# Expert stages with a first gather in four pieces and a third arena tile; both mixers with a new instruction order

## The edit

The early reads and the tile places (`aside`): three arena tiles instead of two in each expert stage, the first with a wait of its own (`even y22` in the even mixer, for the third pair's state product), the third at `odd av3` in the odd one; the second router's tile moves from the arena to the constants. The ring's order for the last twelve tiles of the second expert stage is shifted accordingly. In the expert stages the first gather is done in four pieces, two before the first gate tile and one behind each of the first two; the gathered rows lie where the features were, and the feature transposes move into the overflow path. In the even mixer the buffers are moved (the decays overwrite `LD`, the products `AA`), the first pair's preparation comes ahead of the last two mixes, the other pairs' preparation begins two steps earlier, and each operand has a signal of its own. In the odd mixer `turn(0)` comes behind `query_key(1, 0)` and `states(3)`, and `outputs(2)` ahead of `query_key(1, 2)`.

```diff
@@ Kernel.__init__
-                order, turn = [1, 3, 4, 2, 0, 5, 1, 2, 0, 4, 5, 3], 0
+                order, turn = [2, 0, 1, 3, 4, 5, 2, 0, 1, 4, 5, 3], 0
@@ aside
-                for i in range(2):
-                    at = NA - 2 * SLOT + i * SLOT
-                    out[f"{st}_" + ("g0_3", "u0_0")[i]] = (self.AR[:, at:at + SLOT], sem(f"s_{st}_{i}"), done)
-                r = self.CS_T[:, 1440:1728] if st == "moe0" else self.AR[:, 12300:12588]
-                out[st + "_r"] = (r, sem(f"s_{st}_r"), done if st == "moe1" else None)
+                heads = "odd av3" if done == "odd z3" else done
+                first = "even y22" if done == "even mixed3" else done
+                for name, at, when in (("g0_3", NA - 2 * SLOT, first), ("u0_0", NA - SLOT, done), ("u0_1", NA - 3 * SLOT, heads)):
+                    out[f"{st}_{name}"] = (self.AR[:, at:at + SLOT], sem(f"s_{st}_{name}"), when)
+                r, when = (self.CS_T[:, 1440:1728], None) if st == "moe0" else (self.CS_T[:, 0:288], done and "odd roped1")
+                out[st + "_r"] = (r, sem(f"s_{st}_r"), when)
@@ moe_bufs
-    b.XGs = [buf(8, 4 * CAP) for _ in range(2)]
+    b.XGs = [K.HT[:, i:i + 4, :].rearrange("p a (b c) -> p (a b) c", b=2) for i in (0, 4)]
@@ moe_pe
-    gather(0)
-    ...
+    gather(0, 0, 2)
+    gather(0, 2, 2)
     for q in range(NE // 4):
...
-                if part == "g" and c % 2 == 0:
+                if part == "g" and (c % 2 == 0 or q == 0):
                     pe.wait_ge(*K.after(f"{st} x{q}{2 * c} read"))
...
+                if part == "g" and q == 0 and c < 2:
+                    gather(0, 2 * c + 4, 2)
...
-            gather(q + 1)
-        if q == 1:
-            features_pe(K, pe, st)
+            gather(q + 1, 0, 4)
+            gather(q + 1, 4, 4)
@@ even_act
+    decays(0)
     proj(2)
...
-        a.wait_ge(*K.after(f"even logs{hp}"))
-        a.activation(s.PV, s.PV, ACT.Exp, scale=-decay).then_inc(*S.up(f"even beside{hp}"))
-        ...
+        if hp:
+            decays(hp)
+            yield
+            yield
...
-    staggered((EVERY * hp, chunks(hp)) for hp in range(4))
+    staggered((max(EVERY * hp - 2, 0), chunks(hp)) for hp in range(4))
@@ even_dve
-    mix(8)
-    mix(10)
-    ...
+    v.tensor_copy(b.I2, b.i2).then_inc(*S.up())
+    decays(0)
+    factors(0)
+    through(0)
+    mix(8)
+    own()
+    values(0)
+    mix(10)
...
     def chunks(hp):
-        ...
+        if hp:
+            decays(hp)
+            values(hp)
+            yield
+            factors(hp)
+            yield
+            through(hp)
+        yield
         yield
...
-    staggered([(EVERY * hp, chunks(hp)) for hp in range(4)] + [(3, pooled())])
+    staggered([(max(EVERY * hp - 2, 0), chunks(hp)) for hp in range(4)] + [(3, pooled())])
@@ odd_pe
     outputs(1)
-    turn(0)
     query_key(1, 0)
     states(3)
+    turn(0)
+    outputs(2)
     query_key(1, 2)
-    outputs(2)
     squares(1)
```

More of the change, by code:

```diff
@@ L760, in turn_act @@
     scale_act(K, a, st, 1)
[L763 to L782, removed]
 def moe_pe(K, pe, st):
@@ L804, in moe_pe, with gather @@
     pe.matmul(p[:, 32:64], tri, b.Sf[:, 1, :], start=False, stop=True).then_inc(*S.up(st + " pos"))
-    def gather(q):
+    def gather(q, k0, n):
         s = b.SQs[q % 2].rearrange("p t e c -> p t (e c)")
[L808 to L819, removed]
-    gather(0)
-    p = bank(K, pe, st + " tot")
-    pe.matmul(p[:, 0:32], ones, b.Sf[:, 0, :], start=True, stop=False)
-    pe.matmul(p[:, 0:32], ones, b.Sf[:, 1, :], start=False, stop=True).then_inc(*S.up(st + " tot"))
+        p = bank(K, pe, f"{st} x{q}{k0}")
+        if k0 == 0:
+            pe.wait_ge(*K.after(f"{st} onehot{q}"))
+        if q == 0 and k0 % 4 == 0:
+            for t in range(2):
+                pe.wait_ge(*K.after(f"{st} x{'va'[k0 // 4]}{t}"))
+        for k in range(n):
+            for t in range(2):
+                r = pe.matmul(p[:, k * 128:(k + 1) * 128], b.xn[:, t, (k0 + k) * 128:(k0 + k + 1) * 128],
+                              s[:, t, :], start=t == 0, stop=t == 1)
+        r.then_inc(*S.up(f"{st} x{q}{k0}"))
+    gather(0, 0, 2)
+    gather(0, 2, 2)
     for q in range(NE // 4):
@@ L843, in moe_pe @@
                 r.then_inc(*S.up("free " + name, f"{st} {part}{q}"))
+                if part == "g" and q == 0 and c < 2:
+                    gather(0, 2 * c + 4, 2)
+            if part == "g" and q == 0:
+                p = bank(K, pe, st + " tot")
+                pe.matmul(p[:, 0:32], ones, b.Sf[:, 0, :], start=True, stop=False)
+                pe.matmul(p[:, 0:32], ones, b.Sf[:, 1, :], start=False, stop=True).then_inc(*S.up(st + " tot"))
         p = bank(K, pe, f"{st} sT{q}")
@@ L997, in one_hot, with gathered, weighted @@
                         ALU.is_equal).then_inc(*S.up(f"{st} onehot{q}"))
[L999 to L1005, removed]
+    def gathered(q, k0, n):
+        v.wait_ge(*K.after(f"{st} x{q}{k0}"))
+        v.tensor_tensor(b.XGs[q % 2][:, k0:k0 + n, :],
+                        K.banks[f"{st} x{q}{k0}"].rearrange("p (k n) -> p k n", k=4)[:, 0:n, :],
+                        K.par("g_" + st, k0, n).unsqueeze(2).broadcast_to([128, n, 128]), MUL).then_inc(
+            *S.up(f"{st} x{q}{k0} read"))
+    def weighted(q):
         own()
@@ L1018, in moe_dve @@
     v.reciprocal(b.den, b.den).then_inc(*S.up())
+    gathered(0, 0, 2)
+    gathered(0, 2, 2)
     own()
@@ L1108, in over_pe @@
     with over_path(K, pe, st, "pe", flag, hint):
+        xn = norm_bufs(K, st).xn
+        for k in range(8):
+            for t in range(2):
+                r = pe.transpose(K.ps[:, k // 2, k % 2 * 256 + t * 128:k % 2 * 256 + t * 128 + 128],
+                                 xn[:, t, k * 128:(k + 1) * 128], K.par("ident", 0, 128))
+        r.then_inc(done, 1)
+        pe.wait_ge(act, 8)
         for e in range(NE):
@@ L1132, in over_act @@
     with over_path(K, a, st, "act", flag):
+        a.wait_ge(pe, 1)
+        for k in range(8):
+            a.activation(K.HT[:, k, :], K.ps[:, k // 2, k % 2 * 256:k % 2 * 256 + 256], ACT.Copy,
+                         scale=K.par("g_" + st, k)).then_inc(done, 1)
         for e in range(NE):
-            a.wait_ge(pe, 8 * e + 4)
+            a.wait_ge(pe, 8 * e + 5)
             if e:
@@ L1184, in even_bufs @@
     b.M = buf(14, 256)
-    b.LD, b.AA, b.GG, b.KK = (buf(4, 256) for _ in range(4))
-    b.OT, b.YT = buf(8, 256), buf(4, 256)
+    b.OT = buf(8, 256)
+    b.LD, b.aa_at, b.AA, b.GG, b.KK, b.YT = buf(4, 256), buf.at, *(buf(4, 256) for _ in range(4))
     b.R, b.K2, b.VV = b.M[:, 0:4, :], b.M[:, 4:8, :], b.M[:, 8:12, :]
@@ L1194, in even_bufs @@
     one.PT, one.PV, one.AHRH = buf(256), buf(256), buf(2, 256)
-    one.bh_at, one.bh = buf.at, buf(256)
+    one.SS = buf(256)
+    b.kh, one.BS, one.CS, one.VS = (buf(256) for _ in range(4))
+    one.late = [buf(512)]
     b.i2_at, b.I2 = buf.at, buf(64)
-    b.kh, one.BS, one.CS, one.VS = (buf(256) for _ in range(4))
     one.B6 = buf(6, 512)
+    late = buf.at
+    b.TMP, b.TM2 = buf(4, 256), buf(4, 256)
+    buf.at = late
+    one.late.append(buf(512))
     shared = [buf(512) for _ in range(4)]
-    one.late = [buf(512) for _ in range(4)]
+    one.late += [buf(512) for _ in range(2)]
     one.LRB, one.LRK = b.M[:, 12, :], b.M[:, 13, :]
@@ L1204, in even_bufs @@
     two.PT, two.PV, two.VS = b.R[:, 0, :], b.K2[:, 0, :], b.VV[:, 0, :]
-    two.bh_at, two.bh = 14 * 256 + 12 * 256, b.KK[:, 0, :]
+    two.SS = b.KK[:, 0, :]
     two.BS, two.CS = b.AA[:, 0, :], b.LD[:, 0, :]
@@ L1331, in bi, with ready @@
             def bi(c):
-                at = s.bh_at + (2 * hf + c) * 64
+                at = b.aa_at + hp * 256 + (2 * hf + c) * 64
                 d = b.i2_at - at
                 return K.AR[:, at:at + 2 * d].rearrange("p (x d) -> p x d", x=2)[:, :, 0:64]
+            def ready(x):
+                if hf == 0:
+                    pe.wait_ge(*K.after(f"even {x}{hp}"))
             p = bank(K, pe, nm + "A")
-            if hf == 0:
-                pe.wait_ge(*K.after(f"even chunks{hp}"))
+            ready("bF")
             pair(pe, h.bF, ar, lambda c: p[:, c * 128:(c + 1) * 128].rearrange("p (x n) -> p x n", x=2))
+            ready("kF")
             pair(pe, h.kF, ar, lambda c: p[:, 256 + c * 128:384 + c * 128].rearrange("p (x n) -> p x n", x=2)).then_inc(
@@ L1342, in chunks @@
             p1 = bank(K, pe, nm + "B")
+            ready("aF")
             pair(pe, h.aF, bi, lambda c: p1[:, c * 128:(c + 1) * 128].rearrange("p (x n) -> p x n", x=2))
+            ready("vF")
             split(pe, [[(h.vF[:, c, :], b.i2)] for c in range(2)], lambda c: p1[:, 256 + c * 64:320 + c * 64])
+            ready("bPF")
             split(pe, [[(h.bPF[:, c, :], b.i2)] for c in range(2)], lambda c: p1[:, 384 + c * 64:448 + c * 64]).then_inc(
                 *S.up(nm + "B"))
+        p2 = bank(K, pe, f"even C{hp}")
+        pe.wait_ge(*K.after(f"even kPF{hp}"))
         for h, hf, nm in halves:
```

(70 more changed lines are left out.)

31 lines of the change are left out of this document (15 added, 16 removed).

## The program it belongs to

```python
def first_block(x, ...):            # the stages even, moe0, odd, moe1
    h = x
    h = h + even_mixer(rms_norm(h, g0), ...)     # RWKV-7 heads || pooling
    h = h + hier_moe(rms_norm(h, f0), ...)
    h = h + odd_mixer(rms_norm(h, g1), ...)      # differential attention || S5
    h = h + hier_moe(rms_norm(h, f1), ...)
    return h

def rwkv7_recurrence(r, w, k, v, a, b):   # 8 heads of 64
    # S_t = S_{t-1} (diag(w_t) + a_t b_t^T) + v_t k_t^T ; y_t = S_t r_t
    ...

def hier_moe(h, ...):
    # top-1 of 4 groups, then top-2 of its 8 experts; every selected (token, expert) pair:
    hidden = jax.nn.silu(xb @ w_gate[e]) * (xb @ w_up[e])     # 1024 -> 512
    return (hidden @ w_down[e]) * gt[:, None]                 # 512 -> 1024
```

## Where the time went without the edit

| what | value |
| --- | --- |
| median of three runs | 2713.42 us |
| the profiled execution's own time | 2717.73 us |
| its span in the profile | 2715.9 us |
| TensorE busy | 2311.1 us, 85% |
| VectorE busy | 1263.2 us, 47% |
| ScalarE busy | 941.1 us, 35% |
| read from memory | 659.64 MB, 243 GB/s over the span |
| chain that ended last | TensorE 56%, transfers into the ring 29%, ScalarE 7%, VectorE 6% |

### One profiled run, no edit

One profiled execution on the slowest core, in us unless ns is written; L12 is line 12 of the kernel. 1 busy time (PEld: TensorE's weight loads), 2 busy tenths in 40 slices (PEclk: granted clock), 3 DMA queues, 4 the chain that ended last, 5 costly groups with the idle time before them and its releaser, 6 DMA issues.

```text
span 2715.9 us, 37536 instructions
## 1 busy us (share of the span) xinstructions
PE 2311.1 (85%) x16430; PEld 1755.8 (65%) x16430; DVE 1263.2 (47%) x1914; ACT 941.1 (35%) x1382; POOL 2.4 (0%) x8
## 2 busy tenths in 40 slices
PE   8887866666688866666799999999999999999999
PEld 6675321211275421221299999989979999989997
DVE  2565321212185311111156568765545656866554
ACT  3123200000114100000145557745444455764543
POOL 0000000000000000000000000000000000000000
PEclk9988988888899988888899999999999999999999
DMA  6101999999916799999944453454444435334452
GB/s 276 62 1 43 419 428 428 428 427 428 427 41 250 328 428 428 428 427 427 423 159 163 152 186 128 153 186 174 183 171 162 180 132 189 144 130 170 172 186 101
DMA packets 47818, 663.18 MB, mean 244 GB/s; under 512 B 5280, under 2 KB 5536, under 8 KB 7584
## 3 DMA queue, kind: packets, MB, share of 16 engines
q1 hardware_dynamic: 47072, 657.39, 60.2%
q0 software_dynamic: 576, 3.32, 0.3%
HBM read 659.64 MB, written 1.05 MB: 243 GB/s over the span
## 4 chain that ended last, share of the span: by engine, by line
PE 56%; DMA 29%; ACT 7%; DVE 6%; issue 2%; SPq 0%; DVEq 0%; ACTq 0%
DMA ring<-w_dram 29%; PE ps L2376 7%; PE ps L2377 7%; PE ps L2378 7%; PE ps L1836 4%; PE ps L1249 2%; PE ps L841 2%; PE ps L2629 2%; PE ps L2630 2%; PE ps L2631 2%; ACT r L2353 2%; PE ps L868 2%; PE ps L3229 1%; PE ps L3231 1%; PE ps L3230 1%
## 5 line engine op out<-in xcount | busy, mean ns | idle before, releaser
L2364 DVE TENSOR_TENSOR r<-ring,r 128x1024 fp32r<-128x1024 f32 (+1 forms) x392 | 505.0, 1301 | 346.0 <-ACT r L2353 345.4
L2376 PE MATMUL ps<-r 128*128 128x256 f32 x2112 | 608.5, 288 | 15.8 <-DVE arena L2963 5.7
L2377 PE MATMUL ps<-r 128*128 128x256 f32 x2112 | 598.8, 284 | 0.0
L2378 PE MATMUL ps<-r 128*128 128x256 f32 x2112 | 598.6, 283 | 0.0
L2353 ACT ACTIVATE r<-ring 128x1024 fp32r<-128x1024 f32 (+1 forms) x392 | 429.5, 1116 | 269.3 <-PE ps L2378 132.0
L841 PE MATMUL ps<-ring,arena 128*32 128x512 f32 x1984 | 301.0, 739 | 208.4 <-DMA ring<-w_dram 205.2
L2376 PEld LDWEIGHTS ps<-r 128*128 128x128 f32 x2112 | 405.8, 192 | 23.4 <-issue 7.3
L2377 PEld LDWEIGHTS ps<-r 128*128 128x128 f32 x2112 | 406.2, 192 | 0.2
L2378 PEld LDWEIGHTS ps<-r 128*128 128x128 f32 x2112 | 406.0, 192 | 0.0
L841 PEld LDWEIGHTS ps<-ring,arena 128*32 128x32 f32 x1984 | 62.6, 123 | 436.1 <-DMA ring<-w_dram 218.8
L1048 DVE TENSOR_TENSOR arena<-ps,arena 128x512 f32<-128x512 f32 x16 | 11.1, 691 | 477.7 <-PE ps L841 477.7
(11 more groups left out here) (435 smaller groups left out, 3437.0 us busy)
## 6 DMA issues: line engine op xcount, KB each, us to landing
ring<-w_dram SPq DMA_DIRECT2D x305, 2048.0 KB, 23.7
arena<-w_dram SPq DMA_DIRECT2D x4, 2048.0 KB, 21.6
ring<-w_dram SPq DMA_DIRECT2D x4, 1024.0 KB, 5.0
cst<-w_dram POOLq DMA_DIRECT2D x2, 973.0 KB, 7.8
x<-x_dram SPq DMA_DIRECT2D x1, 1024.0 KB, 6.3
ring<-w_dram SPq DMA_DIRECT2D x2, 512.0 KB, 14.2
out_dram<-x SPq DMA_DIRECT2D x4, 256.0 KB, 2.0
ring<-w_dram SPq DMA_DIRECT2D x1, 768.0 KB, 14.9
```

Source lines behind the costliest of these rows:

```text
L2364: v.tensor_tensor(lo, w, hi.bitcast(F32), SUB).then_inc(*S.up(f"lo {s}", *(["free " + name] if last else [])))
L2376: pe.matmul(out, hi[:, k, :], K.HH[:, k, :], start=k == 0, stop=False)
L2377: pe.matmul(out, hi[:, k, :], K.HL[:, k, :], start=False, stop=False)
L2378: r = pe.matmul(out, lo[:, k, :], K.HH[:, k, :], start=False, stop=k == 7)
```

## On the chip

Run time went down by 1.6%.

The kernel after takes 2672.05 us (median of four runs, 2671.13 to 2673.24), the kernel before 2714.36 us in the same comparison (2712.09 to 2718.98). The ratio is 0.9842 with a 95% interval of 0.9825 to 0.9859, so 42 us are won. The profiled execution's own time is 2672.82 us, its span 2671.0 us, 44.9 us less than the span before.

A forecast was written before the change was run, and what follows sets the result against it. The prediction took the weight queue to set the time where the change acts. Even mixer 20, tiles 10, first gather 4 and odd mixer 4 total 38 us, rounded to 37 against hidden waits: 2676 us, range 2662 to 2693.

The forecast's parts named there:

- the one that it named first: Where the change acts, the weight queue sets the time; it stands still 173.3 us for the even mixer's last result.
- The even mixer's preparation: Even mixer: first pair's preparation moves into idle time, 8 us; the other three pairs' two steps earlier, 12; sum 20 us.
- One more tile in each expert stage: Expert stages: one more tile lands in the arena before the first slot is freed, 4.9 us each, sum 10 us.
- The divided gather: Expert stages: the gate product waits for half of 3.81 us of gather, 2 us per stage, 4 in all.
- The odd mixer: Odd mixer: projections and states ahead of the turn fill TensorE's 6.76 us hole; 4 us, vector engine nearly full.
- What was to bring nothing: Expert stages: overflow path not taken; dropping the feature transposes brings nothing under full transfers.
- The way to the other side: Even mixer: interleaved preparation delays the previous pair's chain 10 us per pair, then about 2722 us; chance of slower 0.03.

## Review

### Why the prediction's range held, and which of its terms were off

The prediction gave 2676 us; 2672.05 us were measured. The main cause is the one that it named first: the weight queue stands still until the even mixer's last result, and that result comes 30.9 us earlier, which carries through the expert stages that stream at full rate. That is 30.9 of 44.9 us between the two profiles. But the mixer was mis-sized, at 20 us: the prediction priced TensorE's waiting, which shrank by 18.3 us, and left out TensorE's clock, which brought another 11.9 us.

- **The even mixer's preparation, 20 us of waiting.** The prediction gave 8 us to the first pair of heads, whose preparation on VectorE now lies ahead of the last mixes, and 12 to the other three, whose preparation begins two steps earlier. From the end of the value projection to the first pair's first product it took 10.8 us before and takes 1.7 after, 9.1 less; TensorE's idle time in the four pairs fell from 32.2 to 23.0 us, 9.2 less. So these two sizes were about right, the second a little large.
- **The step that failed: TensorE's clock, put at nothing.** For the same products of the four pairs TensorE was busy 130.6 us before, at a mean granted clock of 0.88, and is busy 118.8 us after, at 0.98 (1 is the full clock). These 11.9 us are the rest of the 30.2 us won between the value projection and the expert stage. They hang on the places of the preparation: with all of it put back and everything else of the change kept, the mixer took 17.2 us more, 6.6 of it ahead of the first product and the rest in TensorE's busy time (129.8 us at 0.90), with no more idle time in the pairs than after. With one half put back at a time the mixer took 12.3 (first pair) and 8.7 us (the others) more, which don't add up because each half by itself brings most of the lower clock.
- **Not priced either: a signal for each operand.** With the preparation put back and one wait for a pair's last operand besides, another 10.1 us were lost: TensorE then starts a pair behind the last mask and product, and with the signals it multiplies the first factors while VectorE masks the others. But in the kernel after, the last operand of every pair is ready 0.35 to 4 us before the pair's first product, so there the signals start nothing earlier. The signals and the earlier preparation take away the same waiting, and their gains don't add: against late preparation with one wait, the kernel after wins 27.3 us in the mixer. That the earlier preparation alone would win them is read from the trace; it was not run without the signals. 2.9 us are left for the rest of the mixer's edits, hardly more than the 2.5 us by which the same mixer code differed between two runs.
- **One more tile in each expert stage, 4.9 us each.** Right in kind, and the size lies within what was measured. With two arena tiles instead of three the stages took 3.5 and 4.3 us more from their first gate products to their ends, and 3 to 6 us more from their first transposes, by which of the five runs with three tiles and the divided gather they are set against.
- **The divided gather, 2 us in each stage.** With the gather whole, in a single run, the first gate products came 2.2 and 2.8 us later, and the stages' ends 1.2 and 1.9 us. The same stretches spread by 2.5 and 1.9 us among the five runs with the divided gather, so a gain in the first stage is not shown. With the tiles, the expert stages account for 12.7 us between the two profiles; 14 were predicted.
- **The odd mixer, 4 us for TensorE's hole of 6.8 us.** 2.2 us in the profile after. The hole is gone, but the chain there now runs through VectorE, which the prediction called nearly full: TensorE waits for it, and for ScalarE's copy behind it. TensorE's waits in the odd mixer, after:

```profile
PE ps L1887 <- ACT arena L2114: 2.8, 1, 2.8
PE ps L1936 <- DVE arena L2270: 2.8, 1, 2.8
```

Six other runs with the same odd mixer took 155.9 to 157.7 us for it, where the profile after has 159.0 and the one before 161.2. Against that one profile of before, it is worth 3.5 to 5.3 us in these runs, and 4 us was a fair size; in the profile after the granted clock fell to 0.81 over 32 products of the odd mixer that took 8.83 us, and 7.14 us at a clock of 1.00 in another run.
- **What was to bring nothing.** The second block, which the change leaves as it was, took 1354.0 and 1353.9 us. That the feature transposes dropped from the expert stages bring nothing was not tried by itself.
- **The way to the other side**, that the interleaved preparation would delay the previous pair by 10 us: it did not occur. The stretches of the pairs ahead of another are 4.8 to 7.5 us shorter. Its price of 2722 us doesn't follow from its own terms either: three pairs at 10 us are 30 us, which with the other terms of its sum gives some 2705 us, and 2717 us without the 12 us for these pairs.

The terms of the sum came to 38 us and the profile to 44.9: 11 us too little for the mixer, 3 us too much for the expert stages and the odd mixer, and 0.9 us lost at the handoff to the second block. By the medians it was 42 us. That the forecast came within 4 us of the measured time is in part luck, since the clock's share was left out and the other terms made up for some of it.

### What to carry to other kernels

Where a producer makes several operands for one consumer, a single wait for the last of them can hold the consumer up. There are two ways out, and they take away the same waiting: a signal for each operand was worth 10 us here over four rounds as long as the preparation was late, and by the trace nothing once it was done before the consumer came. Such a wait is seen in the chain of waits as a stretch of the producer that ends right ahead of the consumer's first product. Moving the preparation also let TensorE's products run at a higher clock, 11 us that no count of waits shows: beside the waits, compare the busy time of the same products. And where a saturated stream follows a latency-bound stage, what is taken off that stage can arrive in full: of 17.2 and 27.3 us lost in the mixer 17 and 28 us reached the end, of 8.7 and 12.3 us only 4 and 8, in runs whose later stages happened to take some 6 us less. Each buffer that can be filled during the standstill brings about its own transfer time, here 3 to 6 us for 4.9.

### What the runs showed of the hardware

TensorE's granted clock moved the time of unchanged code by several us, and this limits how well the parts above can be told apart. The end of the even mixer's last pair in the kernel after, from the chain of waits (start us, us, what):

```profile
217.21 4.27 PE ps L1261 x64
...
223.66 1.78 PE ps L1261 x48
...
232.41 11.43 PE ps L1490 x26
```

The same code, in the run with two arena tiles:

```profile
218.19 4.26 PE ps L1261 x64
...
224.79 3.08 PE ps L1261 x48
...
235.88 11.43 PE ps L1490 x26
```

The 48 products as stretches, after and with two arena tiles. Columns: stretch, us, busy time of TensorE, weight loads, VectorE, ScalarE, GpSimd, granted clock, DMA share, GB/s:

```profile
223.66:225.44 1.78, 1.76 (x48) 1.62 (x48) 0.70 (x3) 0.28 (x1) 0.00 (x0) 1.00 0.00 0
```

```profile
224.79:227.87 3.08, 3.06 (x48) 2.88 (x48) 0.70 (x3) 0.28 (x1) 0.00 (x0) 0.50 0.00 0
```

From the 64 products to the output products it is 15.2 against 17.7 us; the same 48 products take 1.78 us at a granted clock of 1.00 and 3.08 us at 0.50. These are the two levels of the clock, 2.4 and 1.2 GHz, and the chains of short products, with waits for VectorE and ScalarE between them, run at either. The Trainium skill tells of those two levels, and that activity gives the higher one, in "TensorE: Matmul & The Clock Gate", Part 1; the clocks of 1.00 and 0.50 and the ratio of 1.73 in the two lines agree with the two levels as far as the products' own time goes. In the odd mixer the same 32 products, 74.1 us behind the first expert stage's last copy in both runs, take 8.83 us at a granted clock of 0.81 in the kernel after and 7.14 us at 1.00 in the run with the last three pairs prepared late; in the 10 us ahead TensorE was busy 4.4 us at a clock of 1.00 in the first and 5.8 us at 0.83 in the second.

In the even mixer the earlier preparation kept the clock up: in the stretch of the second pair TensorE is busy 25.2 us for 312 products at a clock of 1.00, and was busy 27.9 us for 304 at 0.83. Of the 17.2 us lost with the preparation put back, 11.0 are such busy time; of the 10.1 us lost with one wait, none is. Why the clock fell where it did is not shown by these runs, beyond what TensorE did ahead of it: with the first pair late, 8.3 us instead of 1.7 lie between the projection's end and the first product, and the pair's stretch behind that has a clock of 0.92 instead of 1.00. The same code differs too: TensorE's busy time in the pairs was 118.8 us after and 122.3 us in the run with two arena tiles. The kernel before alone spread from 2712.09 to 2720.53 us over all comparisons, so differences under some 5 us between single runs, the divided gather's among them, rest on the stretches of the trace and not on the total.
